# A decoder block on eight cores: the first two gate-and-up tiles summed in turn

### Which function is being tuned?

```python
D_MODEL, SEQ, D_FF = 1024, 1024, 2816

def rms_norm(x, w):
    xf = x.astype(jnp.float32)
    y = xf * lax.rsqrt(jnp.mean(xf * xf, axis=-1, keepdims=True) + EPS)
    return (y * w.astype(jnp.float32)).astype(x.dtype)

def swiglu(x, w_gate, w_up, w_down):
    return (jax.nn.silu(x @ w_gate) * (x @ w_up)) @ w_down

x = x + 0.5 * swiglu(rms_norm(x, ffn1_norm), ffn1_w_gate, ffn1_w_up, ffn1_w_down)
...   # short convolution and windowed attention, gated and merged
x = x + 0.5 * swiglu(rms_norm(x, ffn2_norm), ffn2_w_gate, ffn2_w_up, ffn2_w_down)
```

### What does the change do?

The pieces of chunks 0 and 1 alternate in the stream: piece 0 of chunk 0, piece 0 of chunk 1, piece 1 of chunk 0, and so on, so pieces 0, 2, 4, 6 bring the x columns and pieces 1, 3, 5, 7 are weights alone. Chunks 0 and 1 end with pieces 6 and 7; SiLU, product and turn of chunks 0 and 1 move behind. Chunk 2 is summed in two other banks (6 and 7). x's rows and the table are loaded behind piece 9 instead of piece 7. The low part of piece 0 is made in two halves, and its products follow that.

```diff
-HEAD = 2
+FIRST = (0, 2, 4, 6)
+WOVEN = 2 * PPC
...
-SILU_AT = {PPC * (c + 1) - (c == 0): c for c in range(CHUNKS - 1)}
-TURN1_AT = {PPC * (c + 1) + (5 if c == 0 else 3): c for c in range(CHUNKS - 1)}
+SILU_AT = {WOVEN - 1: 0, WOVEN: 1} | {PPC * (c + 1): c for c in range(2, CHUNKS - 1)}
+TURN1_AT = {WOVEN + 2: 0, WOVEN + 4: 1} | {PPC * (c + 1) + 3: c for c in range(2, CHUNKS - 1)}
+def up1_bank(c, b):
+    return 6 + b if c == 2 else c % 2 * 2 + b
...
-            for i in range(1, 4):
-                sp.dma_start(raw[:, i, 0:PIECE + 2 * XW], pieces0[i - 1]).then_inc(first_landed[i - 1], 16)
-            for p in range(2 * HEAD, PIECES):
-                if p == 4 * HEAD:
+            for p in range(1, PIECES):
+                if p in FIRST:
+                    i = p // 2
+                    sp.dma_start(raw[:, i, 0:PIECE + 2 * XW], pieces0[i - 1]).then_inc(first_landed[i - 1], 16)
+                    continue
+                if p == WOVEN + 2:
                     for b in range(2):
                         sp.dma_start(x[:, b, :], x_rows[b]).then_inc(rows_landed[b], 16)
                     sp.dma_start(cst[:, :], table).then_inc(table_landed, 16)
...
+            def first_products():
+                for k in range(2):
+                    h_wait(0, k)
+                    pe.wait_ge(tile_rounded, k + 1)
+                    cols = slice(k * N, (k + 1) * N)
+                    for b in range(2):
+                        hi, lo = normed(k, b)
+                        pe.matmul(bank[:, b, :], hi, w_hi[:, 0, cols], start=k == 0, stop=False)
+                        pe.matmul(bank[:, b, :], lo, w_hi[:, 0, cols], start=False, stop=False)
+                    pe.wait_ge(lo_made, k + 1)
+                    for b in range(2):
+                        last = pe.matmul(bank[:, b, :], normed(k, b)[0], w_lo[:, 0, cols], start=False, stop=False)
+                last.then_inc(multiplied, 1)
...
-            for c in range(CHUNKS):
-                if c >= 2:
+            first_products()
+            for p in range(1, WOVEN):
+                panel_piece(UP1 + p, p // 2 * 2, [(up1_bank(p % 2, b), b) for b in range(2)], KT, normed)
+            for c in range(2, CHUNKS):
+                if c >= 3:
                     pe.wait_ge(hid_made, 2 * (c - 1))
...
-            for k in range(4 * HEAD):
+            for k in range(KT):
...
-            for p in range(2 * HEAD, AHEAD):
-                split_hi(p)
+                if k % 2 and p < FIRST[-1]:
+                    split_hi(p + 1)
             for p in range(UP1, DOWN1):
-                c, i = (p - UP1) // PPC, p % PPC
                 if p in SILU_AT:
-                    silu(0, SILU_AT[p], 0, 2, PPC * (SILU_AT[p] + 1) - 1)
-                split_hi(p + AHEAD)
-                if p == 2 * PPC - 1 - AHEAD:
+                    silu(0, SILU_AT[p], 0, 2, p - 1)
+                if p + AHEAD > FIRST[-1]:
+                    split_hi(p + AHEAD)
+                if p == PPC:
                     for b in range(2):
                         act.wait_ge(rows_landed[b], 16)
                         sum_squares(x[:, b, :], 0, 0, b, prob[:, :, :].rearrange("p a n -> p (a n)"))
...
+            def first_lo(k):
+                dve.wait_ge(tile_rounded, k + 1)
+                cols = slice(k * N, (k + 1) * N)
+                nc.vector.tensor_tensor(w_lo[:, 0, cols], raw_piece(0)[:, k, :], w_hi[:, 0, cols].bitcast(F32),
+                                        ALU.subtract).then_inc(lo_made, 1)
...
                 for k in (2 * i, 2 * i + 1):
                     h_lo(0, k, x_cols(k), slice(0, 2), 1)
-                if i < AHEAD - 1:
-                    split_lo(i)
+                    if i == 0:
+                        first_lo(k)
+                if i:
+                    split_lo(2 * i)
+                if i < 3:
+                    split_lo(2 * i + 1)
             for p in range(UP1, DOWN1):
-                c, i = (p - UP1) // PPC, p % PPC
-                if p in SILU_AT and p > PPC:
+                if p in SILU_AT:
                     hidden(0, SILU_AT[p], 0, 2)
-                weights(p)
-                if p == PPC - 1:
+                if p + AHEAD - 1 > FIRST[-1]:
+                    weights(p)
+                if p == PPC + 1:
                     first_factors()
-                    hidden(0, 0, 0, 2)
...
+    stream[:WOVEN] = stream[:WOVEN].reshape(2, PPC, P, PIECE).transpose(1, 0, 2, 3).reshape(WOVEN, P, PIECE)
```

More of the change, by code:

```diff
@@ L133, in landing_places @@
 def landing_places():
-    free = [(-1, ("raw", j)) for j in range(4 * HEAD, 2 * RAW)] + [(j // 2 + 1, ("raw", j)) for j in range(4 * HEAD)]
+    free = [(-1, ("raw", j)) for j in range(KT, 2 * RAW)] + [(FIRST[j // 2] + 1, ("raw", j)) for j in range(KT)]
     free += [(QP, ("g", j)) for j in range(2)] + [(CONVP, ("h", j)) for j in range(2)]
@@ L140, in landing_places @@
     places, last = {}, {}
-    for p in range(2 * HEAD, PIECES):
+    for p in range(PIECES):
+        if p in FIRST:
+            continue
         at, place = min((f for f in free if f[1][0] != "g" or max(made_at(p), f[0]) <= G_UNTIL), key=lambda f: f[0])
@@ L223, in block_program @@
         raw_landed = {place: sem(f"{place[0]}_landed{place[1]}") for place in sorted({PLACES[p][0] for p in PLACES})}
-        first_landed = [sem(f"first_landed{p}") for p in range(1, 2 * HEAD)]
+        first_landed = [sem(f"first_landed{p}") for p in FIRST[1:]]
         tile_landed = [sem(f"tile_landed{k}") for k in range(2)]
@@ L260, in landed @@
         def landed(p):
-            if p < 2 * HEAD:
-                return first_landed[p - 1], 16
+            if p in FIRST:
+                return first_landed[p // 2 - 1], 16
             place = PLACES[p][0]
-            return raw_landed[place], 16 * sum(PLACES[q][0] == place for q in range(2 * HEAD, p + 1))
+            return raw_landed[place], 16 * sum(PLACES[q][0] == place for q in range(p + 1) if q in PLACES)
         def rounded(p):
-            return (tile_rounded, 2 * p + 2) if p < 2 * HEAD else (hi_made, SPLITS_BEFORE[p] + 1 - 2 * HEAD)
+            if p in FIRST:
+                return tile_rounded, p + 2
+            return hi_made, SPLITS_BEFORE[p] + 1 - sum(q < p for q in FIRST)
         def split(p):
-            return lo_made, SPLITS_BEFORE[p] + 1
+            return lo_made, SPLITS_BEFORE[p] + 2
         def raw_free(p):
@@ L287, in raw_piece @@
                 return raw[:, 0, 0:2 * (N + XW)].rearrange("p (k n) -> p k n", k=2)[:, :, 0:N]
-            if p < 2 * HEAD:
-                return raw[:, p, 0:PIECE]
+            if p in FIRST:
+                return raw[:, p // 2, 0:PIECE]
             kind, j = PLACES[p][0]
@@ L297, in raw_piece @@
             return g2_land[:, j // 2, j % 2 * D:(j % 2 + 1) * D]
-        def in_two(ap):
-            return ap.rearrange("p (k n) -> p k n", k=2)
         def x_cols(k):
@@ L330, in _ @@
                     sp.wait_ge(*raw_free(before))
-                elif place[0] == "raw" and place[1] < 4 * HEAD:
-                    sp.wait_ge(*raw_free(place[1] // 2))
+                elif place[0] == "raw" and place[1] < KT:
+                    sp.wait_ge(*raw_free(FIRST[place[1] // 2]))
                     sp.wait_ge(h_ready, 2 * (place[1] // 2) + 2)
@@ L342, in _ @@
                     sp.wait_ge(weighed, GROUPS)
-                sp.dma_start(raw_piece(p), pieces[p - 2 * HEAD]).then_inc(raw_landed[place], 16)
+                sp.dma_start(raw_piece(p), pieces[sum(q < p for q in PLACES)]).then_inc(raw_landed[place], 16)
             for i in range(2):
@@ L358, in products @@
                 slot = ring(p)
-                if p >= 2 * HEAD:
+                if p not in FIRST:
                     pe.wait_ge(*rounded(p))
                 for dst, hi, lo, cols, first, _ in terms:
-                    if p < 2 * HEAD:
-                        h_wait(0, 2 * p + cols.start // N)
-                        pe.wait_ge(tile_rounded, 2 * p + cols.start // N + 1)
+                    if p in FIRST:
+                        h_wait(0, p + cols.start // N)
+                        pe.wait_ge(tile_rounded, p + cols.start // N + 1)
                     pe.matmul(dst, hi, w_hi[:, slot, cols], start=first, stop=False)
@@ L425, in _ @@
                         turn_hidden(TURN1_AT[UP1 + c * PPC + i], 0, 2)
-                    panel_piece(UP1 + c * PPC + i, 2 * i, [(c % 2 * 2 + b, b) for b in range(2)], KT, normed)
+                    panel_piece(UP1 + c * PPC + i, 2 * i, [(up1_bank(c, b), b) for b in range(2)], KT, normed)
             def turn_x(hf):
@@ L702, in silu @@
                 for b in range(blocks):
-                    src = bank[:, c % 2 * 2 + b if blocks == 2 else UP2_BANKS[c % 4], 0:HC]
+                    src = bank[:, up1_bank(c, b) if blocks == 2 else UP2_BANKS[c % 4], 0:HC]
                     own = b if blocks == 2 else 1
@@ L719, in _ @@
             nc.scalar.activation(warm[:, :], vec[:, 0:1], ACT.Silu)
-            for k in range(4 * HEAD):
```

(34 more changed lines are left out.)

### Where does the old version spend its time?

The page is one execution under the profiler, slowest core; times in us unless marked ns, Lnnn a source line. Parts: engine busy times, 40 slices in busy tenths (PEclk is TensorE's granted clock), DMA queues, the critical chain, the costliest instruction groups (busy, mean ns, idle before and its releaser), DMA issues.

```text
span 422.0 us, 5710 instructions; the slowest of 8 cores (420.5 to 422.0 us)
## 1 busy us (share of the span) xinstructions
PE 414.3 (98%) x2029; PEld 344.0 (82%) x2029; DVE 307.9 (73%) x439; ACT 275.8 (65%) x403; POOL 0.7 (0%) x5
## 2 busy tenths in 40 slices
PE   7989999999999999999999999999999999999996
PEld 5778888888888888888898988987587888888885
DVE  2849555555555545644887799798899999999992
ACT  4758445544544443546976877778678998888870
POOL 0000000000000000000000000000000000000000
PEclk9999999999999999999999999999999999999999
DMA  8999999856567565475999999999999999999800
GB/s 218 324 341 336 338 315 339 285 179 171 179 193 223 182 199 200 146 224 151 316 276 328 321 323 289 278 345 335 323 332 334 344 327 301 343 339 343 262 25 25
DMA packets 30988, 112.34 MB, mean 266 GB/s; under 512 B 3568, under 2 KB 3568, under 8 KB 30960
## 3 DMA queue, kind: packets, MB, share of 16 engines
q1 hardware_dynamic: 30528, 110.90, 81.2%
q10 hardware_dynamic: 432, 1.08, 1.1%
HBM read 111.44 MB, written 0.52 MB: 265 GB/s over the span
## 4 chain that ended last, share of the span: by engine, by line
PE 79%; ACT 5%; DVE 5%; DMA 5%; issue 2%; SPq 2%; ACTq 0%; DVEq 0%
PE bank L365 23%; PE bank L366 23%; PE bank L369 23%; PE bank L388 6%; DMA raw<-w_slabs 5%; PE bank L402 3%; ACT w_hi L674 2%; DVE w_lo L987 2%; SPq L343 1%; PE bank L534 1%; ACT h L788 0%; ACT prob L869 0%; PE bank L510 0%; ACT prob L856 0%; DVE g_lo L1116 0%
## 5 line engine op out<-in xcount | busy, mean ns | idle before, releaser
L987 DVE TENSOR_TENSOR w_lo<-raw,w_hi 128x1024 fp32r<-128x1024 f32 x156 | 187.1, 1219 | 40.6 <-ACT w_hi L674 39.0
L674 ACT ACTIVATE w_hi<-raw 128x1024 fp32r<-128x1024 f32 x152 | 159.7, 1060 | 83.8 <-PE bank L369 82.3
L365 PE MATMUL bank<-w_hi,h 128*128 128x512 f32 (+1 forms) x344 | 135.4, 395 | 2.3 <-ACT w_hi L674 1.3
L366 PE MATMUL bank<-w_hi,h 128*128 128x512 f32 (+1 forms) x344 | 132.2, 386 | 0.0
L369 PE MATMUL bank<-w_lo,h 128*128 128x512 f32 (+1 forms) x344 | 96.5, 385 | 0.0
L365 PEld LDWEIGHTS bank<-w_hi,h 128*128 128x128 f32 x344 | 64.9, 189 | 15.5 <-DVE hid L1052 1.6
L369 PEld LDWEIGHTS bank<-w_lo,h 128*128 128x128 f32 x344 | 63.5, 188 | 13.7 <-DVE w_lo L987 0.4
L366 PEld LDWEIGHTS bank<-w_hi,h 128*128 128x128 f32 x344 | 64.9, 189 | 11.8
L366 PE MATMUL bank<-w_hi,g_lo 128*128 128x512 f32 x172 | 67.0, 389 | 0.0
L365 PE MATMUL bank<-w_hi,g_hi 128*128 128x512 f32 x164 | 64.8, 395 | 0.0
L369 PE MATMUL bank<-w_lo,g_hi 128*128 128x512 f32 x164 | 46.9, 389 | 0.0
(11 more groups left out here) (127 smaller groups left out, 270.1 us busy)
## 6 DMA issues: line engine op xcount, KB each, us to landing
raw<-w_slabs SPq DMA_DIRECT2D x168, 512.0 KB, 9.4
g_land<-w_slabs SPq DMA_DIRECT2D x24, 512.0 KB, 11.8
h_land<-w_slabs SPq DMA_DIRECT2D x10, 512.0 KB, 9.2
raw<-w_pieces SPq DMA_DIRECT2D x3, 768.0 KB, 9.7
x<-x_rows SPq DMA_DIRECT2D x2, 512.0 KB, 18.0
x<-biases ACTq DMA_DIRECT2D x2, 512.0 KB, 9.4
raw<-first SPq DMA_DIRECT2D x2, 384.0 KB, 3.9
out<-x SPq DMA_DIRECT2D x2, 256.0 KB, 2.0
```

Of the source, the lines that this page charges most:

```text
L365: pe.matmul(dst, hi, w_hi[:, slot, cols], start=first, stop=False)
L366: pe.matmul(dst, lo, w_hi[:, slot, cols], start=False, stop=False)
L674: nc.scalar.activation(w_hi[:, ring(p), :], raw_piece(p), ACT.Copy).then_inc(hi_made, 1)
L987: nc.vector.tensor_tensor(lo, raw_piece(p), hi, ALU.subtract).then_inc(lo_made, 1)
```

### What were the times without the change?

| | before |
|---|---|
| time, median of 3 (range) | 424.98 us (423.67 to 425.0) |
| profiled execution, time | 423.76 us |
| its span, slowest core | 422.0 us |
| span of the 8 cores | 420.5 to 422.0 us |
| granted TensorE clock | 0.999 to 1.0 of full on every core |
| busy: PE, DVE, ACT | 414.3, 307.9, 275.8 us |
| rounding of a piece (ACT, L674), mean | 1.06 us |
| low part of a piece (DVE, L987), mean | 1.22 us |
| chain of waits: PE, ACT, DVE, DMA | 79%, 5%, 5%, 5% |

### Did it help?

The kernel needs nearly the same time, 0.36% less.

The changed kernel takes 422.61 us (median of 11 runs, 422.26 to 424.05) against 424.98 us before (median of 11 runs). The ratio is 0.9964, 95% interval 0.995 to 0.9978: faster by 0.36%, about 1.5 us. Ratios leave out executions in which one die ran long at a lower clock, so they differ a little from the ratio of the medians.

A forecast was written before the change was run, and what follows sets the result against it. TensorE was taken to bound the start. Gains of 2.5 us in all from two gaps, less a new wait of 0.9, gave about 1.6 us: likeliest 423.3 us, range 421.6 to 425.0.

The forecast's parts named there:

- the shift reaches the end: Behind the first turn TensorE is busy without a break, so the about 1.6 us won at the start shortens the whole.
- The first gap: TensorE's 1.06 us wait ahead of the second piece; earlier landing and less waiting for its low part win about 1.0 us.
- The second gap: TensorE's 1.25 us wait ahead of the ninth piece, from the first tile's SiLU; claimed to go in full.
- restart: Further gain of 0.2 to 0.4 us claimed with the removal of TensorE's wait ahead of the ninth piece.
- The wait that was to come back: New TensorE wait of about 0.9 us at the hidden tile's turn ahead of piece ten, from x's rows landing later.
- The strongest way to a slower time: x's rows land another 3 us later, the wait before the first turn grows to about 4 us: 426.4 us; slower 0.13.

### Why the sum came out right, and which of its terms did not

The main cause that the runs show for the gain is the earlier start of the second weight piece. Before, it came with 256 KB of x columns in one load and needed h of those columns. Changed, it is weights alone, lands earlier, and TensorE goes on earlier in the median core, though not on every core: over three profiled executions with the old start and three with the new (24 cores each) the second piece begins at 10.85 and 10.12 us in the median, with single cores of the new at up to 11.96. On one chip the change measured 0.9969 of the time before, with the median core 1.12 us shorter; with those 256 KB loaded ahead of the second piece again, and all else as changed, it measured 0.9996, and 0.55 of the 1.12 us was gone. The other 0.57 us has other causes, of which the runs show one, of 0.3 us: the second piece no longer waits so long for its low part.

**That the shift reaches the end: right.** The forecast had TensorE busy without a break behind the first turn. From the start of the ninth piece to the end it took 390.2 to 390.5 us on all 40 cores that were profiled at full clock without a wait at that turn, before and after. What a core wins ahead of the ninth piece is its whole gain.

**The first gap, forecast at 1.0 us: the mechanism right, the size not borne out by the pair of profiles.** The forecast took 0.8 us for the 256 KB and 0.2 us for the low part. Putting the bytes back moved the second piece by 0.73 us, and so do the two medians over 24 cores. But in the profiled executions of before and of the change the second piece starts only 0.32 us earlier in the median core (10.85 to 10.53) and the ninth 0.48 us (30.62 to 30.14); three cores start the second piece later than before. There the 0.2 us of the low part was won and lost again: the second piece took 2.92 us instead of 3.13, and the third 3.12 instead of 2.75. The span of the median core fell by 0.5 us in these two executions (421.0 to 420.5) and by 1.12 us over many executions on another chip.

**The second gap, forecast at 1.25 us and a little of restart: wrong, and this is the step that failed.** The profile of before shows TensorE idle for 1.25 us ahead of the ninth piece, behind the SiLU of the first tile. The forecast booked it in full. But the page is of the slowest core, and the gap stood on that core alone: the second half of x's rows landed there at 25.97 us, on six others at 24.15 to 24.52. With only that SiLU moved behind, the gap was gone on every core and the time was 0.9999 of before (0.9982 to 1.0017): another core was then last by another small wait. Removing one core's wait is worth no more than the distance to the next core, and over the executions on that chip the slowest core stood only 0.65 us above the median one. No row gave the 0.2 to 0.4 us of restart; behind that gap the ninth piece took 2.85 us instead of 2.72, so 0.13.

**The wait that was to come back, forecast at 0.9 us: it did not come.** The hidden tile was ready at 35.70 us on the slowest core, near the forecast 35.3, but TensorE arrived at 36.69 and not at 34.4. On the core that arrived first, at 35.02, the tile had been ready since 34.77, so the wait was missed by only 0.25 us. The arrival was the wrong half: the forecast took its 2.5 us off the late core's times and had the ninth piece at 29.0, where it began at 29.57 to 31.24. On the other chip the tile was ready 0.35 to 2.7 us ahead of the turn on every core. The forecast also took the late loading of x's rows for the cost. Loading them earlier is what cost: with the rows loaded two pieces earlier and all else changed, every core waited 1.26 to 2.29 us at that turn and the kernel measured 1.0051 of before, because ScalarE's list has two roundings ahead of the squares, and their data then landed behind the rows.

So the terms were 1.0 us, 1.25 us with 0.2 to 0.4 of restart, and 0.9 us back. The second was worth nothing measurable by itself on the chip where it was tested and the third was nothing, and these two errors took each other away: 1.6 us forecast, 1.5 us by the ratio. That the sum came so near is luck in that part. The strongest way to a slower time, a growing wait at the first turn, is a real one: it is what the kernel with the rows loaded earlier did, though by the order of the lists and not by late rows.

What stays open is how the 1.5 us of the result divide between all cores and the slowest one. In those runs the eleven executions of the change have the median core at 420.4 and the slowest at 420.8 us; of before only one execution has its spans on record (421.0 and 422.0). The time of an execution stands 1.74 to 1.87 us above the span of its slowest core in the executions that the ratios use. By that, an estimate, the slowest core of before was at about 422.8 us in the median of its ten executions there, and at 421.55 on the chip where the late core was tested. So about 0.6 us belong to all cores, and part of the rest may be late cores or dips of the clock that the experiments saw less of. What the halves of the first low part bring was not separated from noise.

### What carries over to other kernels?

A page of the slowest core shows that core's accidents beside the common bottleneck: look whether the other cores have the same gap before booking it, since taking one core's wait away is worth only the distance to the next core. At the start of a kernel, count the bytes that stand ahead of each piece, and put those that are not needed yet behind it. When a load is moved, follow the list of the engine that uses it: earlier data behind later work is no gain, and the work ahead of it may starve.

### What did the runs show of the hardware?

A TensorE wait of 2.29 us cost more than itself. With x's rows loaded earlier, core 4 waited that long at the first turn; the granted clock, 1.00 until then, was 0.80 and 0.77 in the next stretches of 4 us, and products of 512 columns started 0.43 us apart instead of 0.23 for 3.4 us. About 8 products at 0.2 us more make 1.6 us, and the core ended at 423.8 us against 421.6 in the median. Cores 0 to 3 and 5 to 7 waited 1.26 to 2.05 us at the same place and kept a mean granted clock of 0.999 to 1.0. All three executions of that kernel had at least one core at 0.996; of the 31 of the kernel before on the same chip, 4 had one at 0.996 or 0.995.

The Trainium skill, "TensorE: Matmul & The Clock Gate", "Part 1: The HAM clock gate", states that the clock has two levels, 1.2 and 2.4 GHz, and falls to the lower when the engine idles; and its text gives 426.7 and 215.7 ns from start to start of products of 512 columns at the two. By that, the trace agrees at the lower level (0.43 us); at the upper the rows of this kernel show 0.23 us, somewhat more than stated, and the measurement decides. The fall to the lower level it bears out on core 4 alone, as seven cores idled 1.26 to 2.05 us and kept the upper.

The landing of the same load differs between cores of one execution by more than the change was worth: in the profile before, the second half of x's rows came at 24.15 us on core 1 and at 25.97 us on core 2, at about the same rate over the stretch (304 GB/s each over the first 40 us).
